# Sixteen attention projections of a decoder layer moved into paired products of the gate stage

## The chip, the cores and the metric

The kernel runs on one core of one Trainium2 chip. The metric is the device time of one execution in microseconds (us). Before the change the median of three runs is 1890.29 us (1889.86 to 1890.33); the execution that was profiled took 1890.18 us, and its span, from the first to the last instruction of the trace, is 1888.4 us.

## The reference, cut to what matters

One layer of a hybrid decoder for 1024 prompt tokens and 64 sample tokens (8 sequences of 8). All branches come from one projection of the normalised input, `xn @ w_in`, 1024 x 13312.

```python
D_MODEL = 1024; SEQ = 1024; DEC_BATCH = 8; DEC_SEQ = 8
A_PATTERNS = ((128, 1), (512, 4), (2048, 16))      # (window, dilation)
A_GROUPS = 3; A_HEADS = 4; A_HEAD_DIM = 128
xn = rmsnorm(x, norm_pre)
z = jnp.einsum('bld,dn->bln', xn, w_in)
aq, ak, av, ag, bq, bfg, bi, bg, cu, cg, mg = split_in(z)
...
for g, (win, dil) in enumerate(A_PATTERNS):
    q, k, v = aq[:, :, g], ak[:, :, g], av[:, :, g]
    o, lse = dilated_attn_prompt(q, k, v, dil, win // dil)
    ...
w_grp = jax.nn.softmax(jnp.stack(lses, axis=0), axis=0)
y_a = (sum over g of w_grp[g] * outs[g]) * silu(ag)
...
gates = jax.nn.sigmoid(mg.reshape(b, L, 3, D_MODEL))
merged = gates[:, :, 0] * (y_a @ w_br_a) + gates[:, :, 1] * (y_b @ w_br_b) + gates[:, :, 2] * (y_c @ w_br_c)
return x + rmsnorm(merged @ w_out, norm_post), ...
```

The keys and values of the last tokens are outputs too (`kv128_p` and so on), row by row.

## The kernel before, in words

Everything is kept feature by token: 128 features in the partitions, 1088 tokens (1024 prompt, 64 sample) in the columns. A **unit** is a projection of 128 features for all tokens. Each fp32 product is made of three: high part times high part, low times high, high times low (`x_hi`, `x_lo`, `w_hi`, `w_lo`).

A unit is projected in one of two ways.

- **Directly** (`Conveyor.project`, L236): three chunks of 384, 384 and 320 columns, 24 matmuls each (8 blocks of the 1024 inputs, three products), 72 in all. SP loads the unit's weights (`load`, L200) into one of two slots, POOL splits them (L207, L209), PE projects, ACT empties the chunk's PSUM bank.
- **In pairs** (gate stage, L573): two units as seven products of half the inputs and half the columns (`ORDER`), each 2 x 12 matmuls of 272 columns, 168 in all for two units. Sums of the inputs are made once, those of the weights by DVE for every pair (`w_sums`, L731); POOL splits them (L507, L509); ACT (`copy`, L612) and DVE (L768, L775, L781) put the products together. The bank of the fifth product `r = 4` goes on to take the last, `r = 6`: PE starts on it only after DVE's add (L781). The two finished rows go to DRAM (`gates_d`) from ACT's queue. Ten pairs, all of them merge gates, closed by a sigmoid, are made so.

The stages follow each other: norm, gate stage, attention (four heads), the recurrent branch, pooling, merging. The change touches the gate stage and the attention stage.

In **attention** each head has ten units, all direct: numbers 0, 2, 4 are queries of groups one to three, 1, 3, 5 keys, 6, 7, 8 values, 9 the gate (`COLS`, L1754; the buffers they land in are `DST`, L1756: four feature buffers `qk`, in turn). PE's order is written out by hand (L1922 to L1981): unit 1, unit 2, **score stage one** (`scores(0)`, `k_rows(0)`), units 3, 4, **stage two**, units 5, 6, **stage three**, and then the chunks of units 7 and 8, one by one, between transposes of the sample's cached keys (`keys_t`, L1940), their scores (`key_scores`, L1950) and value rows; unit 9; then probabilities times values (L2027 to L2045), between which the next head's unit 0 is projected. A score stage is 8 score products (L1887) into a ring of three PSUM banks, and transposes of the key rows (L1896 to L1915) into the same ring; it first waits until ACT has emptied the last chunk of its keys (`emptied`, L1881). DVE adds the mask (L2193), finds the maximum (L2210, L2213: `scores_max`) and copies the key rows (L2220, L2233 to L2240), which frees the ring's banks; the cached keys' transposes use the ring next. Before it copies a group's key rows DVE waits until the rows of the group before have left for DRAM (`krow_out`, L2227). ACT empties chunks (L2081 to L2092, the tokens sorted into 1, 4 or 8 classes by dilation), makes exponentials (`exps`, L2104) and issues the key and value rows' DMAs (`rows_out`, L2114 to L2122). SP's queue is in order too: weights, cached keys and values (`load_rows`, L1797 to L1799), statistics, group weights.

## Time and profile before

| | us |
|---|---|
| median of three runs | 1890.29 |
| the profiled execution | 1890.18 |
| its span | 1888.4 |
| TensorE matmuls (PE), busy | 1855.9 (98%) |
| VectorE (DVE), busy | 823.6 (44%) |
| GpSimd (POOL), busy | 523.1 (28%) |
| ScalarE (ACT), busy | 388.6 (21%) |
| mean granted TensorE clock | 0.997 of full speed |

The profile's page gives for each engine its busy time, for groups of like instructions their number, the mean of one and what ended the idle time before them. Matmuls overlap in the trace and their ends are modelled: what a stream of them costs is read from the start of one piece to the start of the next. A timeline row is: start, duration, engine, line, operation, out<-in, shape, count, and in brackets the idle time before it and what ended it.

### The profile page before, as it was taken

The numbers are of one execution on the slowest core, as the hardware profiler recorded it, in microseconds if no ns is written. First come the engines' busy times: TensorE is split into PE (matmuls) and PEld (weight loads), VectorE is DVE, ScalarE is ACT, GpSimd is POOL, SyncE is SP. The second block draws the span as 40 slices with busy tenths as digits, with TensorE's granted clock in tenths as the row PEclk, the third lists the DMA queues.
The fourth block names the chain that finished last, engine by engine and source line by source line (L and its number), as shares of the span: only waits on it lengthen the run. The fifth ranks groups of instructions, "written<-read, shape, count | busy, mean of one in ns | idle before, by whom it ended". The sixth has DMA issues, their size and how long they took to land. (4 is left out here: it accounts for less than half of the span.)

```text
span 1888.4 us, 34540 instructions
## 1 busy us (share of the span) xinstructions
PE 1855.9 (98%) x13888; PEld 1783.9 (94%) x13888; DVE 823.6 (44%) x1390; ACT 388.6 (21%) x929; POOL 523.1 (28%) x354
## 2 busy tenths in 40 slices
PE   7999999999999999999999999999999999999998
PEld 6999999999999999999999999999999999999997
DVE  8723311331231233124175576566466375426623
ACT  6322222211221221221101101101101123213321
POOL 1466643212212221221221122112212233336400
PEclk9999999999999999999999999999999999999999
DMA  5332224243143233414211111112202134656622
GB/s 168 113 106 93 93 92 119 53 111 109 47 96 97 78 64 100 114 44 98 85 46 58 46 56 58 58 44 69 63 28 70 36 118 157 205 168 220 186 76 89
DMA packets 245169, 176.14 MB, mean 93 GB/s; under 512 B 35789, under 2 KB 226637, under 8 KB 245068
## 3 DMA queue, kind: packets, MB, share of 16 engines
q1 hardware_dynamic: 205036, 132.51, 24.8%
q10 hardware_dynamic: 40032, 42.15, 6.4%
q8 instruction: 80, 1.31, 0.3%
q14 instruction: 21, 0.17, 0.0%
HBM read 131.83 MB, written 42.79 MB: 92 GB/s over the span
## 5 line engine op out<-in xcount | busy, mean ns | idle before, releaser
L236 PE MATMUL psum<-x_hi,w_hi 128*128 128x384 f32 (+1 forms) x2208 | 728.5, 335 | 6.2 <-PEq L129 3.8
L236 PE MATMUL psum<-x_lo,w_hi 128*128 128x384 f32 (+1 forms) x2208 | 712.2, 327 | 0.0
L207 POOL CAST w_hi<-w_raw 128x1024 fp32r<-128x1024 f32 (+1 forms) x108 | 120.5, 1116 | 1139.2 <-PE psum L236 883.9
L236 PEld LDWEIGHTS psum<-x_hi,w_hi 128*128 128x128 f32 x2208 | 415.9, 188 | 19.9 <-issue 13.9
L236 PEld LDWEIGHTS psum<-x_lo,w_hi 128*128 128x128 f32 x2208 | 416.4, 189 | 0.0
L236 PE MATMUL psum<-x_hi,w_lo 128*128 128x384 f32 (+1 forms) x2208 | 412.0, 326 | 0.0
L236 PEld LDWEIGHTS psum<-x_hi,w_lo 128*128 128x128 f32 x2208 | 370.5, 188 | 0.0
L209 POOL TENSOR_TENSOR w_lo<-w_raw,w_hi 128x1024 fp32r<-128x1024 f32 (+1 forms) x108 | 262.5, 2430 | 8.6
L2081 ACT ACTIVATE a_feature<-psum 128x384 f32<-128x384 f32 (+1 forms) x100 | 45.2, 452 | 349.6 <-PE psum L236 349.6
L2193 DVE TENSOR_TENSOR a_prob<-psum,band 128x128 f32<-128x128 f32 (+1 forms) x64 | 21.5, 378 | 200.1 <-PE psum L1887 198.9
L1399 PEld LDWEIGHTS psum<-b_q_decayed,b_k_decayed 128*64 128x64 f32 x1584 | 51.3, 138 | 12.9 <-issue 8.4
L236 PE MATMUL psum<-m_y_lo,w_hi 128*128 128x384 f32 (+1 forms) x192 | 61.3, 330 | 0.0
L236 PE MATMUL psum<-m_y_hi,w_hi 128*128 128x384 f32 (+1 forms) x192 | 60.9, 328 | 0.0
L1544 DVE COPY_PREDICATED b_att<-b_level,psum 64x256 f32<-64x256 int32 (+2 forms) x136 | 58.7, 431 | 2.3
L1399 PE MATMUL psum<-b_q_decayed,b_k_decayed 128*64 128x32 f32 x1584 | 56.6, 224 | 0.7
L573 PE MATMUL psum<-g_sum_hi,w_hi 128*128 128x272 f32 x320 | 53.2, 288 | 1.7 <-DVE x_rows L781 1.7
L250 ACT ACTIVATE c_ext<-psum 128x384 f32<-128x384 f32 (+1 forms) x69 | 31.2, 471 | 114.1 <-PE psum L236 114.1
L573 PE MATMUL psum<-g_sum_lo,w_hi 128*128 128x272 f32 x320 | 52.9, 287 | 0.0
L573 PE MATMUL psum<-g_sum_hi,w_lo 128*128 128x272 f32 x320 | 52.8, 287 | 0.0
L612 ACT ACTIVATE x_rows<-psum 128x272 f32<-128x272 f32 x80 | 31.6, 398 | 101.7 <-PE psum L573 101.7
L573 PEld LDWEIGHTS psum<-g_sum_hi,w_hi 128*128 128x128 f32 x320 | 45.0, 188 | 1.9 <-DVE x_rows L781 1.9
L573 PEld LDWEIGHTS psum<-g_sum_hi,w_lo 128*128 128x128 f32 x320 | 45.0, 188 | 0.0
(284 smaller groups left out, 2503.9 us busy)
## 6 DMA issues: line engine op xcount, KB each, us to landing
w_raw<-in_w_in SPq DMA_DIRECT2D x94, 512.0 KB, 4.0
gate_rows<-x_rows ACTq DMA_DIRECT2D x20, 544.0 KB, 2.7
s_cached<-in_cache_kv_w SPq DMA_DIRECT2D x128, 64.0 KB, 2.5
s_cached<-in_cache_kv_w SPq DMA_DIRECT2D x64, 128.0 KB, 2.4
spare<-branch_outputs SPq DMA_DIRECT2D x13, 544.0 KB, 6.2
a_feature<-group_weights SPq DMA_DIRECT2D x12, 512.0 KB, 5.8
c_gate<-gate_rows SPq DMA_DIRECT2D x11, 544.0 KB, 4.8
c_gate_raw<-gate_rows SPq DMA_DIRECT2D x11, 544.0 KB, 4.0
```

The costliest lines, as they stand in the source:

```text
L207: pool.tensor_copy(w_hi[:, s, 0:nko, :], w_raw[:, s, 0:nko, :]).then_inc(self.hi_ready, 1)
L209: pool.tensor_tensor(w_lo[:, s, 0:nko, :], w_raw[:, s, 0:nko, :], w_hi[:, s, 0:nko, :].bitcast(F32), ALU.subtract)\
L236: mm = pe.matmul(psum[:, c, 0:n], w[:, s, k, :], x[:, k, t0:t0 + n], start=step is first, stop=step is last)
L250: act.activation(dst[:, t0:t0 + n], psum[:, c, 0:n], func).then_inc(self.bank_free, 1)
L573: mm = pe.matmul(bank(n, r, j), ring(w, m)[:, k, :], piece(x, j)[:, k, :], start=(r in (0, 1, 3) and at == 0), stop=(at == len(steps) - 1) ...
L612: return act.activation(dst, bank(n, r, j), func).then_inc(copied, 1)
L1399: mm = pe.matmul(bank[r:r + HP, b * wq:(b + 1) * wq], kr[:, t0 + r:t0 + r + HP], second(q[:, t0 + r:t0 + r + HP], n), start=True, stop=True)
L1544: ins = dve.copy_predicated(dst, msk, src)
L2081: ins = act.activation(by_class(DST[j][:, 0:SEQ], g)[:, :, t0 // STEP[g]:end // STEP[g]], psum[:, c, 0:end - t0].rearrange("p (m r) -> p r ...
L2193: ins = dve.tensor_tensor(prob[:, a:a + w], ps_, mask, ALU.add)
```

## The change

Units 2, 4, 5 and 6 of every head, sixteen in all (queries of groups two and three, keys of group three, values of group one), are no longer projected in the attention stage. The gate stage makes them as eight more pairs (`PAIRS` 18, `ROWS`), with no sigmoid, sorted into classes as they are put together (`add`, and ACT's last copy), and writes 16 more rows to `gate_rows`. In attention SP loads each row back (`row`) into the feature buffer in which the unit stood, ACT copies the sample's queries and keys out of it (`sample_of`), and PE waits for the row (`ready`). PE's order becomes unit 1, stage one, unit 3, stage two, chunk 0 of unit 7, stage three, and then as before without that chunk. SP's order is new, and the cached keys (`keys_in`) are loaded later.

```diff
-            PAIRS = 10
+            GATE_PAIRS, PAIRS = 10, 18
             HK, HN, N = KO // 2, NT // 2, NT // 4
             ORDER = (0, 3, 1, 2, 5, 4, 6)
-            SHIFT = 66
+            SHIFT = 7 * PAIRS - 4
...
+                ROWS = ((COL_AQ + GROUP, 1), (COL_AQ + 2 * GROUP, 2), (COL_AK + 2 * GROUP, 2), (COL_AV, 0),)
...
+                def by_class(n, x, t0, end):
+
+                    step = (1, 4, 8)[ROWS[(n - GATE_PAIRS) // 2][1]] if n >= GATE_PAIRS else 1
+                    return x[:, 0:SEQ].rearrange("p (r m) -> p r m", r=step)[:, :, t0 // step:end // step]
...
+                def in_order(n, x, w):
+
+                    step = (1, 4, 8)[ROWS[(n - GATE_PAIRS) // 2][1]] if n >= GATE_PAIRS else 1
+                    return x[:, 0:w].rearrange("p (m r) -> p r m", r=step)
...
+                            if n < GATE_PAIRS:
...
+                            else:
+                                at = ROWS[(n - GATE_PAIRS) // 2][0] + (n - GATE_PAIRS) % 2 * 2 * P
...
                             act.wait_ge(summed, 6 * n + 4)
-                            act.activation(outs[0], outs[0], ACT.Sigmoid).then_inc(closed, 1)
-                            act.wait_ge(closed, 2 * n + 2)
+                            if n < GATE_PAIRS:
+                                act.activation(outs[0], outs[0], ACT.Sigmoid).then_inc(closed, 1)
+                                act.wait_ge(closed, 2 * n + 2)
                             act.dma_start(gates_d[2 * n + 2], outs[0]).then_inc(out[0], 16)
...
+                            if n < GATE_PAIRS:
...
+                            else:
+                                for j in range(2):
+                                    product_done(act, n, 6, j)
+                                    act.activation(by_class(n, outs[1], j * N, (j + 1) * N), in_order(n, bank(n, 6, j), N),
+                                                   ACT.Copy).then_inc(copied, 1)
                             act.wait_ge(copied, 8 * n + 8)
...
                             act.dma_start(gates_d[2 * n + 3], outs[1]).then_inc(out[1], 16)
...
+                        def add(dst, t0, n, r, j, kept):
+                            if n < GATE_PAIRS:
+                                ins = dve.tensor_tensor(dst[:, t0:t0 + N], bank(n, r, j), kept, ALU.add)
+                            else:
+                                w = min(N, SEQ - t0)
+                                ins = dve.tensor_tensor(by_class(n, dst, t0, t0 + w), in_order(n, bank(n, r, j), w),
+                                                        in_order(n, kept, w), ALU.add)
+                                if w < N:
+                                    ins = dve.tensor_tensor(dst[:, SEQ:NT], bank(n, r, j)[:, w:N], kept[:, w:N], ALU.add)
+                            ins.then_inc(summed, 1)
...
-                                dve.tensor_tensor(outs[0][:, j * N:(j + 1) * N], bank(n, 3, j), kept1[j], ALU.add)\
-                                    .then_inc(summed, 1)
+                                add(outs[0], j * N, n, 3, j, kept1[j])
...
-            UNITS, MISC = 10, 48
+            UNITS, MISC = 6, 48
...
+                FROM_ROWS = (2, 4, 5, 6)
+                HERE = [j for j in range(len(COLS)) if j not in FROM_ROWS]
+                AT = {j: n for n, j in enumerate(HERE)}
+                sample_ready = sem("a_sample_ready", scope)
+                row_in = {j: sem(f"a_row_in{j}", scope) for j in FROM_ROWS}
...
+                            sp.wait_ge(y_ready, h + 1)
+                            sp.sem_inc(cv.held_sp, 1)
+                            row(2)
+                            weights(3)
+                            sp.wait_ge(scores_max, h * AG + 1)
+                            sp.sem_inc(cv.held_sp, 1)
+                            row(4)
+                            sp.wait_ge(krow_ready, h * 6 + 1)
+                            sp.sem_inc(cv.held_sp, 1)
+                            row(5)
+                            weights(7)
+                            sp.wait_ge(s_o_done, h + 1)
+                            sp.sem_inc(cv.held_sp, 1)
+                            keys_in(0)
+                            keys_in(1)
+                            sp.wait_ge(scores_max, h * AG + 2)
+                            sp.sem_inc(cv.held_sp, 1)
+                            row(6)
+                            weights(8)
+                            for b in range(4):
+                                load_rows(sp, kv[VC[b]], b, 1, hd, v_in[b])
+                            weights(9)
                             cv.load(sp, h * UNITS + UNITS, 0, after[0])
...
+                            def ready(j):
+                                if j in FROM_ROWS:
+                                    pe.wait_ge(row_in[j], h * 16 + 16)
+                                else:
+                                    cv.emptied(pe, u + AT[j])
...
                             def scores(g):
-                                cv.emptied(pe, u + U_K[g])
+                                ready(U_Q[g])
+                                ready(U_K[g])
...
                             unit(1)
-                            unit(2)
                             scores(0)
                             k_rows(0)
                             unit(3)
-                            unit(4)
                             scores(1)
                             k_rows(1)
-                            unit(5)
-                            unit(6)
+                            chunk(7, 0)
+                            pe.wait_ge(sample_ready, h + 1)
                             scores(2)
                             k_rows(2)
...
-                            chunk(7, 0)
                             keys_t(0)
                             keys_t(1)
                             chunk(7, 1)
...
+                            def sample_of(j):
+                                act.wait_ge(row_in[j], h * 16 + 16)
+                                new = DST[j][:, SEQ:NT]
+                                if j in U_Q:
+                                    g = U_Q.index(j)
+                                    own_queries(g, new)
+                                    return act.activation(qh[:, g, :], new, ACT.Copy)
+                                return act.activation(kh[:, U_K.index(j), :], new, ACT.Copy)
...
                             unit(1)
-                            unit(2)
+                            sample_of(2)
                             unit(3)
                             exps(0)
                             act.wait_ge(krow_ready, h * 6 + 1)
                             rows_out(0, 0, krow, krow_out)
-                            unit(4)
-                            unit(5)
+                            sample_of(4)
+                            sample_of(5).then_inc(sample_ready, 1)
                             exps(1)
                             act.wait_ge(krow_ready, h * 6 + 2)
                             rows_out(1, 0, krow, krow_out)
-                            unit(6)
                             chunk(7, 0)
                             exps(2)
                             chunk(7, 1)
...
```

How the order of the instructions moves, at two places. First PE around score stage three of the first head, before (L1887 are the scores, L1898 and L1896 the key rows, L236 the chunks, L1940 the transposes of the cached keys):

```order
L236 MATMUL psum<-x_hi,w_lo 128x320 x8
L1887 MATMUL psum<-a_feature 128x128 x8
L1898 MATMUL psum<-ident,a_feature 128x128 x8
L1896 MATMUL psum<-ident,s_k 64x128
L236 MATMUL psum<-x_hi,w_hi 128x384
```

and with the change (the same lines are L1954, L1965, L1963 and L2005; the piece begins with the end of stage two, L1977 and L1982, and the rows left out are the middle of one chunk):

```order
L1977 MATMUL psum<-ident,a_feature 128x128 x4
L1982 MATMUL psum<-ident,s_k 64x128
L236 MATMUL psum<-x_hi,w_hi 128x384
...
L236 MATMUL psum<-x_hi,w_lo 128x384 x8
L1954 MATMUL psum<-a_feature 128x128 x8
L1965 MATMUL psum<-ident,a_feature 128x128 x8
L1963 MATMUL psum<-ident,s_k 64x128
L2005 MATMUL psum<-ident,s_cached 128x128 x8
L236 MATMUL psum<-x_hi,w_hi 128x384
```

The chunk that stood between the key rows and the cached keys' transposes now stands ahead of the stage, and the transposes follow the key rows at once.

Second, SP's queue in the last head after the cached keys, before (L200 are weights, L1797 to L1799 cached keys or values, L1826 and L1829 the statistics):

```order
L1797 DMA s_cached<-in_cache_kv_w 128x128
L1798 DMA s_cached<-in_cache_kv_w 128x2x128
L1799 DMA s_cached<-in_cache_kv_w 128x1x128
L200 DMA w_raw<-in_w_in 128x8x128 x4
L1826 DMA stat_rows<-a_stats 512x2x2
L1829 DMA stat_rows<-a_stats 1024x1x2
```

and with the change (L1850 is the load of a row, L1831 to L1833 the cached keys and values; left out are the other cached values):

```order
L1831 DMA s_cached<-in_cache_kv_w 128x128
L1832 DMA s_cached<-in_cache_kv_w 128x2x128
L1833 DMA s_cached<-in_cache_kv_w 128x1x128
L1850 DMA a_feature<-gate_rows 128x1088
L200 DMA w_raw<-in_w_in 128x8x128
L1831 DMA s_cached<-in_cache_kv_w 128x128
...
L200 DMA w_raw<-in_w_in 128x8x128 x2
L1883 DMA stat_rows<-a_stats 512x2x2
```

The row of unit 6, the weights of unit 8 and the cached values now stand behind all the cached keys, and behind a wait for stage two's maximum.

## Rows read from the trace of the kernel before

**Rows 1.** The page, part 1, busy time by engine.

```profile
PE 1855.9 (98%) x13888; PEld 1783.9 (94%) x13888; DVE 823.6 (44%) x1390; ACT 388.6 (21%) x929; POOL 523.1 (28%) x354
```

**Rows 2.** Timeline, PE, first head: unit 2 begins; stage one begins.

```profile
289.81 0.34 PE L236 MATMUL psum<-x_hi,w_hi 128*128 128x384 f32 x1
...
301.68 3.41 PE L1887 MATMUL psum<-a_feature 128*128 128x128 f32 x16
```

**Rows 3.** Timeline, ACT, gate stage: the same instruction of two pairs in turn.

```profile
175.32 1.11 ACT L659 ACTIVATE x_rows<-x_rows 128x1088 f32<-128x1088 f32 x1 [3.02 <-DVE x_rows L775]
...
196.32 1.11 ACT L659 ACTIVATE x_rows<-x_rows 128x1088 f32<-128x1088 f32 x1 [3.02 <-DVE x_rows L775]
```

**Rows 4.** Timeline, ACT: the last copy out of unit 1's last chunk.

```profile
290.29 0.22 ACT L2092 ACTIVATE s_k<-psum 128x64 f32<-128x64 f32 x1
```

**Rows 5.** Timeline, ACT and PE: a bank emptied by ACT; the matmul that waited for it.

```profile
911.33 0.49 ACT L250 ACTIVATE b_forget_new<-psum 128x384 f32<-128x384 f32 x1 [30.66 <-PEq L1802]
...
911.96 0.41 PE L236 MATMUL psum<-x_hi,w_hi 128*128 128x384 f32 x1 [1.14 <-ACT b_forget_new L250]
```

**Rows 6.** Timeline, DVE and PE: a bank added by DVE; the matmul that waited for it.

```profile
71.99 0.43 DVE L781 TENSOR_TENSOR x_rows<-psum,x_rows 128x272 f32<-128x272 f32 x1
...
72.48 0.39 PE L573 MATMUL psum<-g_sum_hi,w_hi 128*128 128x272 f32 x1 [1.71 <-DVE x_rows L781]
```

**Rows 7.** Timeline, PE and DVE: stage three, unit 7's chunk 0, the cached keys' transposes.

```profile
355.72 1.95 PE L1887 MATMUL psum<-a_feature 128*128 128x128 f32 x16
...
358.52 0.41 PE L236 MATMUL psum<-x_hi,w_hi 128*128 128x384 f32 x1
...
359.67 0.69 DVE L2220 COPY a_k_rows<-psum 128x512 f32<-128x512 f32 x1
...
362.76 1.03 PE L1940 MATMUL psum<-ident,s_cached 128*128 128x128 f32 x8
363.55 0.42 PE L236 MATMUL psum<-x_hi,w_hi 128*128 128x384 f32 x1
```

**Rows 8.** Timeline, PE and DVE: stage two begins; the next chunk; DVE's maximum.

```profile
328.86 2.78 PE L1887 MATMUL psum<-a_feature 128*128 128x128 f32 x16
...
331.94 0.42 PE L236 MATMUL psum<-x_hi,w_hi 128*128 128x384 f32 x1
...
334.18 0.17 DVE L2213 TENSOR_SCALAR a_stats<-a_max 128x8 f32<-128x8 f32 x1
```

**Rows 9.** Timeline, ACT: stage two's first exponential; the issue of its key rows' second DMA.

```profile
344.44 0.40 ACT L2104 ACTIVATE a_prob<-a_prob,a_stats 128x128 f32<-128x128 f32 x1
...
346.30 0.60 ACTq L2122 DMA_DIRECT2D out_kv_s<-a_k_rows  x1
```

**Rows 10.** DMA issues at 346 us, then at 401 to 404 and at 406 us: count, KB, us to landing.

```profile
out_kv_s<-a_k_rows ACTq DMA_DIRECT2D x1, 32.0 KB, 2.3
...
a_feature<-group_weights SPq DMA_DIRECT2D x3, 512.0 KB, 5.0
w_raw<-in_w_in SPq DMA_DIRECT2D x2, 512.0 KB, 8.2
...
out_kv_s<-a_v_rows ACTq DMA_DIRECT2D x1, 32.0 KB, 7.0
```

**Rows 11.** Timeline, PE, first matmul of the last stage; then a window (PE, PEld, DVE, ACT, POOL, PEclk).

```profile
1573.83 0.41 PE L236 MATMUL psum<-x_hi,w_hi 128*128 128x384 f32 x1 [2.61 <-PEq L129]
...
1574.90:1578.20 3.30, 3.30 (x12) 3.30 (x11) 3.07 (x3) 2.20 (x3) 0.50 (x1) 0.50 0.97 328
```

**Rows 12.** Timeline, DVE and PE, gate stage: the add of `r = 4`; `r = 6` begins.

```profile
197.41 0.44 DVE L781 TENSOR_TENSOR x_rows<-psum,x_rows 128x272 f32<-128x272 f32 x1 [1.12 <-PE psum L573]
...
198.63 0.67 PE L573 MATMUL psum<-g_sum_hi,w_hi 128*128 128x272 f32 x4
```

**Rows 13.** Groups by line and shape, ACT: copies that sort into classes; plain copies.

```profile
L2081 ACT ACTIVATE a_feature<-psum 128x384 f32<-128x384 f32 x47 | 23.0, 490 | 168.6 <-PE psum L236 168.6
...
L250 ACT ACTIVATE a_feature<-psum 128x384 f32<-128x384 f32 x6 | 2.9, 490 | 57.9 <-PE psum L236 57.9
```

More of the change, by code:

```diff
@@ L780, in _ @@
                                 product_done(dve, n, 4, j)
[L781 to L782 removed]
+                                add(outs[1], HN + j * N, n, 4, j, kept5[j])
                             if n == 0:
@@ new lines, in row, with weights @@
+                            def row(j, dst=None):
+                                dst = DST[j] if dst is None else dst
+                                sp.dma_start(dst[:, :], gates_d[bass.ds(h + (22 + AH * FROM_ROWS.index(j)), 1), :, :]
+                                             .rearrange("o p t -> p (o t)")).then_inc(row_in[j], 16)
+                            def weights(j):
+                                cv.load(sp, h * UNITS + AT[j], AT[j] % 2, col(w_in, h * P + COLS[j]))
+                            sp.wait_ge(y_ready, h + 1)
@@ L2086, in chunk @@
                                     if j in U_Q:
-                                        act.wait_ge(q_own_clear, 1)
-                                        for r in range(2):
-                                            act.activation(diagonal(qown[:, g, r * 4 * QB:(r + 1) * 4 * QB]),
-                                                           new[:, r * QB:(r + 1) * QB].rearrange("p (b t) -> p b t", t=TB),
-                                                           ACT.Copy)
+                                        own_queries(g, new)
                                     ins = act.activation(qh[:, g, :] if j in U_Q else kh[:, g, :] if j in U_K else
@@ L2153, in head @@
                             for c in range(NCH):
-                                cv.empty(act, u + U_G, c, gate, ACT.Sigmoid, raw=graw)
+                                cv.empty(act, u + AT[U_G], c, gate, ACT.Sigmoid, raw=graw)
                             act.wait_ge(krow_ready, h * 6 + 5)
```

56 lines of the change are left out of this document (27 added, 29 removed).

## The prediction, made before the changed kernel ran

> **What bounds the kernel now.** I read the busy times first: PE has matmuls in flight for 98% of the span, every other engine for less than half [rows 1]. So a change is worth what it does to PE's stream: the matmuls it takes out or puts in, and the waits that it opens in a stream that hardly has any. Then I read the timeline of PE in the first head, for what a unit costs from start to start [rows 2], and of the gate stage for the same of a pair [rows 3]. Last come the places where PE would meet a wait: the end of unit 1 [rows 4], the rows on what PE does after such a wait [rows 5, 6], and stages two and three with DVE beside them [rows 7, 8].
>
> The sum is made against the profiled execution, 1890.18 us (span 1888.4 us and 1.8 us around it), 0.1 us below the median of the three runs.
>
> **What is taken out.** Unit 2 starts at 289.81 and stage one right behind it at 301.68 [rows 2]: 11.87 us for 72 matmuls. Four units of four heads leave attention: 16 x 11.87 = 189.9 us of PE.
>
> **What is put in.** The same ACT instruction of two pairs in turn starts at 175.32 and 196.32 [rows 3]: a pair costs 21.00 us, with PE as the bound. Eight pairs are 168.0 us. The seven products save an eighth of the matmul columns; in the time they save 2.74 us of two units' 23.74, a little less than an eighth, since the shorter matmuls cost more per column. Gross saving: 189.9 - 168.0 = **21.9 us**.
>
> In the new pairs ACT's sigmoids go, which only ACT did. DVE's adds change shape: from the four- and eight-class groups the operands are read with a step of 4 or 8, and the last piece takes a second, short add. PE waits on an add soonest at `r = 6`: the add of `r = 4` runs from 197.41 to 197.85 and PE comes to `r = 6` at 198.63 [rows 12], 0.78 us later. So an add may take 1.2 us, 2.8 times what it takes now, before it costs anything. ACT's copies out of PSUM that sort into classes take 490 ns, and plain ones of the same size 490 ns [rows 13]: a step costs nothing there, and I take nothing for the adds. The Trainium skill speaks against this: by "SBUF — State Buffer", section "Door 1: The DMA port swizzle", an access pattern that enters a new 16-byte line with each fp32 element pays a penalty, and that holds for these adds' SBUF operand. No row here has such an operand on DVE. By the row the adds stay at 0.44 us, by the rule they grow; the sum changes by neither until they pass 1.2 us, and the case beyond is a rival below.
>
> **What is opened: the keys' last copy, twice a head.** Stage one now follows unit 1 directly, stage two unit 3; before, a unit of 11.87 us lay between. The stage waits until ACT has emptied the last chunk. For unit 1 the next PE work started at 289.81 [rows 2], while ACT's last copy ended at 290.29 + 0.22 = 290.51 [rows 4]. From the end of such a copy (911.82) to the matmul that waited (911.96) it is 0.14 us [rows 5]. So PE would start at 290.65 and loses 0.84 us. Eight times: 6.7 us. As bounds: the copy cannot be hidden, so at least 0.5 us each; above, 1.0.
>
> **What is opened: the ring in stage three, once a head.** PE starts stage three at 355.72 and is through with scores and key rows at 358.52 [rows 7]. DVE's first copy of the key rows, which frees the bank that the cached keys' transposes need, ran from 359.67 to 360.36 [rows 7]. Before, unit 7's chunk 0 (358.52 to 362.76) hid this; now that chunk stands ahead of the stage. After an add by DVE ended (72.42) the matmul that waited started 0.06 us later [rows 6]. So the first set of transposes starts at 360.42. Two sets take 0.79 us [rows 7], 0.4 each. The second needs DVE's second copy: 0.69 more, 361.05, start at 361.11, end at 361.51. Unhindered the end would be 358.52 + 0.79 = 359.31. Loss 2.2 us, in four heads **8.8 us**.
>
> **What DVE itself may wait for.** It copies group three's key rows only when group two's have left for DRAM. Counted from stage two's start (328.86): the maximum is there at 5.5 [rows 8], ACT's exponentials begin, and the second of the two writes is issued 1.86 later [rows 9], at 7.4. Stage three starts after stage two's 3.08 and the chunk's 4.24, at 7.3 [rows 7, 8], and DVE wants to copy 3.95 later, at 11.3. In the trace of before the write took 2.3 us [rows 10]: 9.7, in time. But now one 544 KB row and one 512 KB weight load are issued in the same microsecond. Where three loads of 512 KB and two of weights had just been issued, such a write took 7.0 us [rows 10]: 14.4, which is 3.1 late. I take two fifths of the way, for two loads in place of five: 4.2 us, 11.6, 0.3 late, 1.2 us for four heads. Both ends (0 and 3.1 a head) stay for the range.
>
> **Edits at no cost.** The rows and weights that are loaded behind stage one's maximum have unit 3 and stage two (11.87 + 3.08 us) to land, twice the 7.0 us of the slowest write above [rows 2, 8, 10]. ACT's `sample_of` copies are a few of 0.2 us [rows 4], behind stage one's exponentials and within stage two and the chunk; if they were late, `sample_ready` would hold stage three. SP issues the statistics behind four cached values' loads now, but exponentials and loads both start sooner against stage three; the stretch from there to the probabilities loses a 4.24 us chunk and gains 2.2, so 2 us of slack go there, and DVE's pass over the gate is next in line.
>
> **Sum.** -21.9 + 6.7 + 8.8 + 1.2 = -5.2 us: 1890.2 - 5.2 = **1885.0 us**, span 1883.2.
>
> **The rivals.**
> (a) *The clock falls in the third wait.* After 2.61 us of idle PE the granted clock was 0.50, that is 1.2 instead of 2.4 GHz, for 3.3 us [rows 11]; after 1.71 us [rows 6] the following matmuls were not slowed. Here PE is idle for some 1.8 us between short transposes, nearer the second row, yet with thin work on both sides. A stretch of 3.3 us at half clock costs 1.65 us: 1886.7 with one head, 1888.3 with two, 1891.6 with all four. By the Trainium skill ("TensorE: Matmul & The Clock Gate", section "HAM oscillation — how this bites in real kernels") a wait that recurs in a loop can put the engine back to half clock each time; the rows bear it out for the longer wait alone.
> (b) *The key rows' writes land late.* If they take the 7.0 us of [rows 10], DVE is 3.1 us late in each head: -21.9 + 15.5 + 12.4 = +6.0, **1896.2, slower than before**. It decides from 5.5 us between issue and landing (1.6 late, break-even); beyond 6.4 us the kernel is measurably slower. For it: all 24 cached-key loads and a row now lie in the queue ahead. Against it: those key loads are paced by their issue, not a backlog as in [rows 10].
> (c) *The strided adds are four times as long*, 1.76 us: 0.6 late at `r = 6`, twice in each of six pairs, 7 us: 1892.
> (d) *The waits are shorter.* With 0.5 us for the keys' copies, 1.9 for the ring and no late write: -21.9 + 4.0 + 7.6 = -10.3, 1879.9. The stated bounds allow it, but the rows give no reason why the copies should be quicker.
> That the change does not do what it says is not among them: the order of both stages was read, and the number of matmuls follows.
>
> **How the numbers follow.** Forecast, with writes from in time to 0.6 late (1883.8 to 1886.2): 0.50. Rival (a): 0.23. Rival (b), with writes from one microsecond late: 0.13. (c): 0.04. (d): 0.10. A measurement of this kernel tells 0.2%, 3.8 us, from no change: faster is below 1886.4, slower above 1894.1. Faster: the forecast, (d), and a little of (c) with smaller stalls: 0.60. Slower: the far end of (b) and (a) and (b) together: 0.08. The rest, most of (a) and half of (b), is 0.32. The range: 1881.5 leaves out the far end of (d), 1891.0 all four heads of (a) and the upper half of (b), together a little under 2 in 10.
>
> **What would show it.** Pairs 11 to 18 at 21.0 us each from start to start, with no idle PE in front of `r = 6`. In each head PE idle in front of stages one and two, ended by ACT's `L2152` copies, about 0.84 us of stream each, and in front of the cached keys' transposes, ended by DVE's key-row copy, about 2 us. DVE's first key-row copy of stage three right behind its maximum: if it has a gap ended by the DMA of group two's key rows, (b) is at work. A clock row of 0.50 in attention would be (a). The forecast is wrong if attention shrinks by less than 170 us, or if the new pairs take longer than 22 us.

## The result, and the profile of the changed kernel

The changed kernel takes 1892.44 us (median of 14 runs, 1888.13 to 1897.92); the kernel before 1888.79 (14 runs, 1887.88 to 1890.36). The ratio is 1.0018, 95% interval 1.0011 to 1.0026: a little slower where 5 us less were forecast, and outside the range. The first thing to see is the spread: 10 us between runs, 2.5 us before. The profiled execution, 1890.27 us with a span of 1888.1, is one of the quicker runs.

The page, part 1, for [rows 1]:

```profile
PE 1837.7 (97%) x14080; PEld 1762.2 (93%) x14080; DVE 885.2 (47%) x1486; ACT 393.2 (21%) x941; POOL 582.4 (31%) x434
```

PE's matmuls take 18.2 us less than before (1855.9), but the span only 0.3 us: PE waits for the rest. The gate stage is as forecast. The same copy by ACT in two new pairs in turn (timeline, ACT), for [rows 3]:

```profile
284.49 0.40 ACT L686 ACTIVATE x_rows<-psum 128x272 f32<-128x272 f32 x1 [7.09 <-PE psum L587]
...
305.49 0.40 ACT L686 ACTIVATE x_rows<-psum 128x272 f32<-128x272 f32 x1 [7.09 <-PE psum L587]
```

21.00 us a pair, with no idle PE. Attention is not. A window over it in the kernel before, then in this one (length, then PE's busy time):

```profile
277.88:911.96 634.08, 630.70 (x4388) 610.49 (x4389) 165.47 (x379) 121.90 (x404) 137.08 (x80) 1.00 0.34 87
```

```profile
446.00:912.87 466.87, 445.84 (x3236) 422.57 (x3237) 166.45 (x379) 100.98 (x352) 82.45 (x48) 1.00 0.52 118
```

It shrinks by 167.2 us where the forecast had 173.2 (189.9 less 16.7) and named less than 170 as a sign of being wrong: PE is idle for 21 us of the stage, not 3. The mean busy share of the 16 DMA engines goes from 0.34 to 0.52 (the last but one figure): much the same 55 MB (87 GB/s for 634 us, 118 for 467) now pass in three quarters of the time. PE's waits in this stage (L236 left out; total us, times, longest):

```profile
...
PE psum L2005 <- DVE a_k_rows L2295: 10.3, 4, 4.0
...
PE psum L1954 <- issue: 2.5, 4, 0.6
PE psum L1954 <- ACT s_k L2152: 2.5, 4, 0.6
PE psum L2015 <- DVE s_k_feature L2321: 2.2, 2, 1.6
```

`L1954` is the start of stages one and two (0.63 us of idle each, foreseen). `L2005` is the wait of the cached keys' transposes, called the **third wait** below: 1.86, 2.57, 1.86 and 4.03 us in the four heads (counted 0 to 3). `L2015` was not foreseen: the last key scores, 0.67 us in head 0 and 1.57 in head 2.

Head 3, timeline of SP, ACT, DVE and PE, for [rows 7, 9]:

```profile
828.12 0.52 SPq L1850 DMA_DIRECT2D a_feature<-gate_rows  x1
...
828.61 0.62 ACTq L2192 DMA_DIRECT2D out_kv_p<-a_k_rows  x1
828.75 0.38 SPq L200 DMA_DIRECT2D w_raw<-in_w_in  x1
...
829.27 0.66 ACTq L2198 DMA_DIRECT2D out_kv_s<-a_k_rows  x1
...
833.19 0.17 DVE L2288 TENSOR_SCALAR a_stats<-a_max 128x8 f32<-128x8 f32 x1
...
835.55 1.48 DVE L2295 COPY a_k_rows<-psum 128x512 f32<-128x512 f32 x3 [2.19 <-DMA out_kv_s<-a_k_rows]
...
836.39 1.55 PE L2005 MATMUL psum<-ident,s_cached 128*128 128x128 f32 x8 [4.03 <-DVE a_k_rows L2295]
```

This is rival (b) at work in one head: DVE has its maximum at 833.36 and could copy stage three's key rows, but the second part of group two's write is out until some 835.5 (829.27 and the 6.2 us below), so 2.19 us pass (0.73 in head 1, none in heads 0 and 2). Just ahead of the write's first part SP has issued row 6 (`L1850`), and between its two parts unit 8's weights (`L200`). How long the same writes took in head 0 and in head 3 (DMA issues, KB each, us to landing):

```profile
out_kv_p<-a_k_rows ACTq DMA_DIRECT2D x1, 256.0 KB, 3.0
...
out_kv_s<-a_k_rows ACTq DMA_DIRECT2D x1, 32.0 KB, 3.0
```

```profile
a_feature<-gate_rows SPq DMA_DIRECT2D x1, 544.0 KB, 4.2
w_raw<-in_w_in SPq DMA_DIRECT2D x1, 512.0 KB, 6.3
out_kv_p<-a_k_rows ACTq DMA_DIRECT2D x1, 256.0 KB, 6.2
...
out_kv_s<-a_k_rows ACTq DMA_DIRECT2D x1, 32.0 KB, 6.2
```

And rival (a) behind it. Windows of 3.4 us after the third wait in head 1 and in head 3 (the figure behind POOL's count is the granted clock):

```profile
603.20:606.60 3.40, 3.40 (x22) 3.22 (x23) 1.93 (x4) 1.66 (x10) 0.74 (x1) 1.00 1.11 272
837.60:841.00 3.40, 3.40 (x14) 3.40 (x13) 1.03 (x2) 0.00 (x0) 1.14 (x1) 0.57 0.87 242
```

In head 1 it stays at 1.00, in head 3 it is 0.5 for most of the window, that is 1.2 GHz. Half of 3.4 us is 1.7; from head to head such a fall costs 1.5 us (e8 below). The clocks averaged over whole runs go from 0.992 to 0.997 here; 14 runs average 0.995.

The unforeseen wait at the last key scores (timeline, SP and DVE, head 0):

```profile
492.48 0.55 SPq L1833 DMA_DIRECT2D s_cached<-in_cache_kv_w  x1
493.39 2.66 SPq L200 DMA_DIRECT2D w_raw<-in_w_in  x2
496.38 0.79 SPq L1883 DMA_DIRECT2D stat_rows<-a_stats  x1
...
508.46 0.17 DVE L2342 TENSOR_TENSOR a_least<-a_stats,a_stats_by_token 128x8 f32<-128x8 f32 x1 [6.12 <-DMA a_stats_by_token<-stat_rows]
...
511.11 1.29 DVE L2321 COPY s_k_feature<-psum 128x512 f32<-128x512 f32 x2 [0.22 <-DVE a_weight L2356]
```

SP sends the statistics 14.1 us after stage three begins (482.32), against 11.0 before (355.72 to 366.75), behind twelve loads of cached values and two of weights. DVE waits 6.12 us for them, and the copies of the last cached keys stand behind that in its program.

### The profile page after: what moved, and what is told of

Same layout as the page of the kernel before. It is cut to its first block and busy times, and to the rows that moved or that the text cites. A ratio compares the mean times of both kernels' runs of the same rounds, so it can differ in the third digit from the quotient of the medians.

```text
span 1888.1 us, 35249 instructions
## 1 busy us (share of the span) xinstructions
PE 1837.7 (97%) x14080; PEld 1762.2 (93%) x14080; DVE 885.2 (47%) x1486; ACT 393.2 (21%) x941; POOL 582.4 (31%) x434
## 5 line engine op out<-in xcount | busy, mean ns | idle before, releaser
L236 PE MATMUL psum<-x_hi,w_hi 128*128 128x384 f32 (+1 forms) x1824 | 604.6, 336 | 6.4 <-PEq L129 3.9
L236 PE MATMUL psum<-x_lo,w_hi 128*128 128x384 f32 (+1 forms) x1824 | 588.4, 327 | 0.0
L236 PEld LDWEIGHTS psum<-x_hi,w_hi 128*128 128x128 f32 x1824 | 343.9, 189 | 19.9 <-issue 14.4
L236 PEld LDWEIGHTS psum<-x_lo,w_hi 128*128 128x128 f32 x1824 | 344.2, 189 | 0.0
L236 PE MATMUL psum<-x_hi,w_lo 128*128 128x384 f32 (+1 forms) x1824 | 341.1, 326 | 0.0
L236 PEld LDWEIGHTS psum<-x_hi,w_lo 128*128 128x128 f32 x1824 | 306.1, 188 | 0.0
L523 POOL TENSOR_TENSOR w_lo<-x_rows,w_hi 128x512 fp32r<-128x512 f32 x61 | 81.8, 1341 | 4.9
L587 PEld LDWEIGHTS psum<-g_sum_lo,w_hi 128*128 128x128 f32 x576 | 80.7, 188 | 0.0
L587 PE MATMUL psum<-x_hi,w_hi 128*128 128x272 f32 x432 | 72.0, 289 | 1.1 <-ACT x_rows L626 0.5
L587 PE MATMUL psum<-x_lo,w_hi 128*128 128x272 f32 x432 | 72.1, 289 | 0.0
L587 PE MATMUL psum<-x_hi,w_lo 128*128 128x272 f32 x432 | 71.9, 288 | 0.0
```

The costliest lines, as they stand in the source:

```text
L236: mm = pe.matmul(psum[:, c, 0:n], w[:, s, k, :], x[:, k, t0:t0 + n], start=step is first, stop=step is last)
L523: pool.tensor_tensor(ring(w_lo, m), source(n, r), ring(w_hi, m).bitcast(F32), ALU.subtract)\
L587: mm = pe.matmul(bank(n, r, j), ring(w, m)[:, k, :], piece(x, j)[:, k, :], start=(r in (0, 1, 3) and at == 0), stop=(at == len(steps) - 1) ...
```

## The experiments

Two theories: **A**, the third wait, with a write that lands late by another amount in each run (A1) and a clock that falls behind it (A2); **C**, SP's order holds up the chain of statistics and group weights. B and D, and the rivals, are in the expectations. The runs were taken on several chips, on which the median of the kernel before lies between 1888.8 and 1890.0 us; every ratio is to the kernel before on the run's own chip. Line numbers shift by a few from kernel to kernel.

**e1: group two's key rows in another buffer,** that of the third value rows, which is free until DVE fills it with them.

```
- rows_out(1, 0, krow, krow_out)
+ rows_out(1, 0, vrow[2], krow1_out)
- dve.tensor_copy(krow[:, 1:TILES:2, :], ...
+ dve.tensor_copy(vrow[2][:, 1:TILES:2, :], ...
```

> Group two's key rows are put into a buffer of their own, so DVE's copy of stage three's key rows no longer waits for their write to DRAM. Theory A (the changed kernel's time varies because that write lands late by another amount in each run, and the clock falls after the longer waits): the wait in front of the cached keys' transposes is 1.86 us in all four heads, as in heads 0 and 2 of the changed kernel's trace; without the 2.9 us of lateness in heads 1 and 3 and the 1.7 us of half clock in head 3 the profiled 1890.27 becomes 1885.7, and with a clock fall later in the program as in some runs of the kernel before, the median is 1885.5 to 1887.5, all runs within 3 us of each other. Theory B (the clock falls already after the 1.86 us wait, whatever the writes do): the median stays at 1889 or above and the clocks of the runs still lie between 0.992 and 0.996.

Measured: 1890.73 us (11 runs, 1887.97 to 1898.07), ratio 1.0014 (1.0005 to 1.0024). The third wait is 1.85 us in all four heads, so the late write is gone, but the median fell by 1.7 us only, the clocks lie at 0.993 to 0.996, and the runs are still 10 us apart. So A1 is not what makes the spread, and theory B holds. Windows of this run, one per head, the granted clock again behind POOL's count:

```profile
488.50:491.90 3.40, 3.40 (x13) 3.40 (x12) 0.64 (x2) 0.87 (x6) 0.40 (x1) 0.50 1.14 291
604.60:608.00 3.40, 3.40 (x12) 3.40 (x11) 0.70 (x2) 0.93 (x6) 1.57 (x2) 0.50 1.00 234
720.60:724.00 3.40, 3.40 (x12) 3.40 (x11) 0.88 (x2) 1.10 (x6) 1.13 (x2) 0.50 1.10 273
836.70:840.10 3.40, 3.40 (x13) 3.40 (x12) 0.94 (x2) 1.16 (x7) 2.80 (x2) 0.50 1.07 276
```

The clock falls behind a wait of 1.85 us, in every head of this execution; in the changed kernel's own trace it did not fall behind waits of 1.86 and 2.57 us (windows from 487.1, 603.2 and 717.9: 1.00). So A2 does not need the late write, and does not come each time.

**e2: DVE copies the last cached keys ahead of the weights.** `key_features(6)` and `(7)` go in front of the wait for the statistics.

> DVE copies the last two sets of cached keys ahead of the weights of the groups, which wait for the statistics from DRAM. Theory A (in heads 0 and 2 the statistics came back late and PE's last key scores waited 0.67 and 1.57 us for the copies queued behind them): no wait is left in front of the last key scores, and the median falls by 1.5 to 3.5 us against 1892.4, to 1889 to 1891, with the spread between runs as wide as it was. Rival (the weights that now come later are late for the probabilities' pass): a wait of 1 to 2 us on the group weights in front of the first probabilities' transposes, and no gain.

Measured: 1891.94 us (12 runs, 1888.03 to 1896.45). No wait is left at the last key scores, but the 1.5 to 3.5 us expected did not come: the 0.5 us gained is below what these runs can tell. In its trace the fold of the samples waits 0.44 us once, for DVE's first pass with the group weights: behind the one joint of the chain stands the next.

**e3: PE works through the third wait.**

```
- mm = pe.transpose(bank[0:NS, 0:P], sample, ident[:, :])
+ for _ in range(times):
+     mm = pe.transpose(bank[0:NS, 0:P], sample, ident[:, :])
...
- rows(src, M_K[g], sample)
+ rows(src, M_K[g], sample, 18)
```

> Behind stage three's key rows PE repeats the last transposition of 64 samples 17 times into the same bank, some 1.9 us, so that it works through most of the wait in place of idling; DVE's copies take that bank last. Nothing is taken out and nothing becomes ready sooner. Theory A (a part of the loss is the clock that falls after the wait: the 14 clocks of the changed kernel average 0.995 against 0.997, two falls of 3.4 us at half clock, 3.4 us in all): the idle in front of the cached keys' transposes falls to below 0.5 us where the write is in time, the clocks rise to 0.996 to 0.997 and the median falls by 2 to 4 us, to 1888.4 to 1890.4. Rival (late writes alone make the difference): the clocks and the median stay, 1891.5 to 1893.

Measured: 1891.40 us (11 runs, 1889.07 to 1895.65). In the profiled run the clock stays at 1.00 through all of attention, yet the median falls by 1.0 us, not by 2 to 4: PE meets the statistics instead and waits 5.1 us in three heads at the last key scores. Inconclusive alone: what is saved at the first wait is lost at the second.

**e4: every chunk one place earlier.** Chunk 1 of unit 7 stands ahead of the cached keys, chunk 2 of unit 8 ahead of the last key scores.

```
+ chunk(7, 1)
  keys_t(0)
  keys_t(1)
- chunk(7, 1)
+ chunk(7, 2)
...
+ chunk(8, 2)
  key_scores(6).then_inc(s_scores_done, 1)
...
- chunk(8, 2)
  v_rows(1)
```

> Each chunk of units 7 and 8 from the second on goes one place earlier: a chunk lies again between stage three and the cached keys' transposes, and the last key scores come one chunk later. Theory A (the third wait with its late writes and clock falls, and the wait of the last key scores, are the whole of the loss): no wait is left at either place; against the profiled 1890.27 the waits' 8.7 us, the lateness of 2.9, the half clock of 1.7 and the 2.2 at the last key scores go: 1874.8, median 1874 to 1877, runs within 3 us. Rival (DVE or ACT is late for another step as soon as PE comes sooner): a new wait ahead of the key scores or of the sample probabilities, and 1878 or above.

Measured: 1882.48 us (6 runs, 1879.27 to 1886.67), ratio 0.9963 (0.9949 to 0.9977). The third wait is gone whole, also the 8.8 us that the forecast had for it, but the 1874 to 1877 us expected were missed and the rival, a new wait, came. The runs part by their clocks: three at 0.999 take 1879.3 to 1880.6 us, three at 0.995 to 0.997 1884.4 to 1886.7. New waits in attention:

```profile
...
PE psum L2084 <- DVE s_o_rows L2398: 4.4, 3, 1.9
...
PE psum L2015 <- DVE s_k_feature L2321: 1.5, 2, 1.0
```

`L2084` is the fold: PE waits for DVE, DVE for the group weights' loads. That is theory C's chain.

**e5 and e6: the statistics ahead in SP's queue,** in the changed kernel and in e4.

```
- for b in range(4): load_rows(sp, kv[VC[b]], b, 1, hd, v_in[b])
- weights(9)
- cv.load(sp, h * UNITS + UNITS, 0, after[0])
  sp.wait_ge(exp_done, h * AG + AG)
  ...
+ weights(9)
  sp.wait_ge(stats_out, h * 32 + 32)
  ...
+ for b in range(4): load_rows(sp, kv[VC[b]], b, 1, hd, v_in[b])
+ cv.load(sp, h * UNITS + UNITS, 0, after[0])
  sp.wait_ge(keys_used, h + 1)
```

> SP sends the statistics ahead of four cached values' loads and the next head's weights; all else as changed. Theory C (a chain of transfers decides beside the third wait: statistics out, back, weights of the groups out, back; in the changed kernel SP issues the statistics 14.1 us after stage three begins, against 11.0 in the kernel before, because twelve loads and a wait for a weight slot stand ahead, and they land up to 10 us later): the statistics leave some 7 us after stage three begins, no wait is left in front of the last key scores or of the fold of the samples, and the median falls by 2 to 4 us against 1892.4, to 1888.4 to 1890.4, still with a spread from late key-row writes and clock falls. Rival (the third wait is all): median 1891.5 to 1893.

> The chunks one place earlier, as in e4, and the statistics ahead in SP's queue. Theory C: of e4's 1884.4 (profiled run) the waits at the last key scores (0.96 and 0.53) and at the fold (1.22, 1.31 and 1.89) go, and the fall of the clock behind the longest of them (1.7 us): 1876.8; median 1874.5 to 1877.5, all runs within 3 us. Rival (the spread of e4 comes from elsewhere): median 1880 or above, runs 7 us apart.

Measured: e5 1891.75 us (11 runs, 1890.17 to 1893.34), e6 1888.04 (11 runs, 1882.47 to 1893.21): e6 is 5.6 us slower than e4. Both expectations failed. The last key scores no longer wait, but the fold does, up to 4.17 us. Why, in e6's head 0 (timeline, DVE and SP):

```profile
507.09 0.32 DVE L2355 TENSOR_TENSOR a_weight<-a_group_exp,a_denominator 128x8 f32<-128x8 f32 x3
```

```profile
515.75 0.55 SPq L1833 DMA_DIRECT2D s_cached<-in_cache_kv_w  x1
516.54 2.14 SPq L1901 DMA_DIRECT2D group_weights<-a_weight  x3
```

```profile
541.00 0.69 DVE L2392 TENSOR_TENSOR a_prob_t<-psum,a_feature 128x512 f32<-128x512 f32 x1 [9.10 <-DMA a_feature<-group_weights]
```

DVE has the weights at 507.4; SP issues them at 516.54, because the loads that I had moved behind the statistics now stand in front of them. Out and back, the weights reach DVE at 541.0.

**e7 and e8: all causes out but the third wait itself,** e1 with e5's order; in e7 PE is busy in the wait as in e3, in e8 it idles.

> The third wait is left where it is, but all that makes it vary is taken out: group two's key rows in a buffer of their own (e1), PE busy through the wait (e3), statistics ahead (e5). Theory A and C together (the forecast's two waits stand, and late writes, the clock and the statistics' chain are the rest): e1's profiled 1889.35 less its four stretches at half clock of 1.7 us each is 1882.6; median 1881.5 to 1884.5, all runs within 3 us, clocks 0.997 to 0.999. Rival (something else in the changed kernel costs 4 us or more): 1886 or above.

> As e7, but PE idles in the third wait (1.86 us in every head). Theory A with the clock falling after that wait in some heads of some runs: each fall costs 1.7 us, so the runs lie between 1882 and 1890 with clocks of 0.993 to 0.998, the slower ones with the lower clocks, median 1884 to 1888, 1.5 to 4 us above e7. Rival (only waits longer than 1.86 us bring the clock down): as e7, 1881.5 to 1884.5, clocks 0.997 to 0.999.

Measured: e7 1888.14 us (11 runs, 1885.44 to 1890.65), e8 1889.42 (11 runs, 1886.78 to 1893.00). Both levels were missed. e7's trace shows why, the reason of e6: it waits 5.2 us at the fold. e8's trace gives the price of a fall of the clock. Stage one of heads 1, 2 and 3 (PE), and the clock after the third wait of heads 1 and 2:

```profile
574.83 0.35 PE L1954 MATMUL psum<-a_feature 128*128 128x128 f32 x1 [0.64 <-ACT s_k L2153]
...
691.07 0.35 PE L1954 MATMUL psum<-a_feature 128*128 128x128 f32 x1 [0.64 <-ACT s_k L2153]
...
805.76 0.35 PE L1954 MATMUL psum<-a_feature 128*128 128x128 f32 x1 [0.64 <-ACT s_k L2153]
```

```profile
603.95:607.25 3.30, 3.30 (x13) 3.30 (x13) 1.38 (x2) 1.66 (x10) 0.88 (x1) 0.50 0.20 55
719.50:722.80 3.30, 3.30 (x21) 3.12 (x22) 1.91 (x4) 2.36 (x13) 0.45 (x1) 1.00 0.56 168
```

Head 1, with a fall, takes 116.24 us, head 2, with the same waits and none, 114.69: 1.55 us less. Both kernels are repeated below with a better order.

**e9 to e12: the whole chain first in SP's queue.** Statistics out and back, four cached values, the group weights as soon as DVE has them, then the rest. e9 is this on e4, e10 on e7 and e12 on e8 in place of e5's order, e11 on the changed kernel.

```
  sp.dma_start(where, wt[:, :, g], ...).then_inc(weights_out, 16)
+ cv.load(sp, h * UNITS + UNITS, 0, after[0])
+ sp.wait_ge(keys_used, h + 1)
...
+ for b in range(4, NB): load_rows(sp, kv[VC[b]], b, 1, hd, v_in[b])
  sp.wait_ge(weights_out, h * 48 + 48)
```

> As e4, and the whole chain of the statistics goes first in SP's queue: statistics out, back, four cached values' loads, then the weights of the groups out as soon as DVE has them, and only then the other four values' loads. In e6 the weights stood behind 24 loads and left at 516.54, 9 us after DVE had them. Theory C (SP's order holds up the weights, and the fold of the samples waits for them): the weights leave some 8 us sooner, no wait is left at the fold or at the last key scores, and e4's 1884.4 less those waits (5.9) and the clock fall behind one of them (1.7) is 1876.8: median 1875 to 1878, runs within 3 us. Rival (the transfers themselves are slow, whatever their place): waits of over 1 us at the fold remain, 1880 or above.

> As e7 (key rows of group two in a buffer of their own, PE busy in the third wait), with e9's order of SP in place of e5's. Theories A and C together: e7's profiled span of 1886.1 less its three waits at the fold (1.20, 2.22 and 1.78) is 1880.9, with 2.1 us around it 1883.0: median 1881.5 to 1884.5, runs within 3 us, clocks 0.997 to 0.999. That would be the forecast's sum (1885.0) without its late writes and with a clock fall less. Rival (a further cost in the new pairs or in attention): 1886 or above.

> The changed kernel with e9's order of SP alone. Theory C: no waits at the last key scores and the fold, those of the third wait stay (1.86 us, late writes of 0 to 2.2 us, clock falls): median 2 to 5 us below the changed kernel's 1892.4, 1887.4 to 1890.4, with the slower runs at the lower clocks. Rival (third wait alone): 1891.5 or above.

> As e10, but PE idles in the third wait (1.86 us in each head). Theory A with the clock falling behind that wait in some heads: 1.7 us for each, runs of 1881.5 to 1890 in the order of their clocks, median 1.5 to 5 us above e10. Rival (a wait of 1.86 us costs nothing but itself): as e10, within 1 us.

Measured: e9 **1877.91** us (5 runs, 1876.57 to 1878.04), ratio 0.9936 (0.9923 to 0.9950); e10 1884.03 (7 runs, 1881.79 to 1885.25), 0.9971 (0.9960 to 0.9982); e11 1891.28 (11 runs, 1888.20 to 1893.59), 1.0008 (0.9999 to 1.0017); e12 1887.22 (11 runs, 1885.00 to 1891.24), 0.9989 (0.9980 to 0.9998). e9, e10 and e12 came at the medians expected (e10 with runs 3.5 us apart, not 3, and clocks down to 0.996); e11 missed, its 1.2 us are less than 2 to 5. Yet neither key scores nor fold wait in any of the four traces. e12's waits in attention:

```profile
...
PE psum L2004 <- DVE a_k_rows L2296: 7.4, 4, 1.9
...
PE psum L1953 <- issue: 2.5, 4, 0.6
PE psum L1953 <- ACT s_k L2152: 2.5, 4, 0.6
```

So the medians part in three: from the changed kernel to e11 1.2 us (SP's order), from e11 to e12 4.1 (the write in time), from e12 to e10 3.2 (PE busy in the third wait). The last two steps compare runs taken on one chip. The first does not, and its 1.2 us are not told from nothing: e11's runs (1888.20 to 1893.59) lie within those of the changed kernel.

The traces say what is in the other two. Attention takes 465.52 us in e11's, 461.45 in e12's and 460.00 in e10's. Of the first 4.07 us, 2.8 are the late write (third waits of 10.2 us against 7.4); the rest is about one fall of the clock, two in e11 against one in e12. Of the 1.45 us from e12 to e10, that one fall is all. The profiled executions of e12 and e10 lie 5.1 us apart, since e12's has a fall in the last stage too (window 1569.7 to 1576.3: 0.50), as the kernel before has one there [rows 11]; how much of the 3.2 us by medians such falls elsewhere make is not shown. In e12 the times follow the clocks: seven runs at 0.996 to 0.998 take 1885.0 to 1887.7 us and one 1888.75, the three at 0.994 and 0.995 1889.8 to 1891.2.

Over all traces the clock falls in or behind the third wait in 15 of 32 heads where PE idles there (the changed kernel, e1, e2, e5, e8, e11, e12, e13) and in none of 12 where it works through (e3, e7, e10): 9 of the 24 waits of 1.85 us, 6 of the 8 longer ones. That is the best evidence for A2.

e9 is 11.7 us below the kernel before on its chip and 14.5 below the changed kernel, and its runs lie within 1.5 us; what is left there are two waits for cached values, 0.21 and 0.90 us.

**e13: why the write is late.** As e11, but row 6 and unit 8's weights are loaded later.

```
- sp.wait_ge(scores_max, h * AG + 2)
+ sp.wait_ge(krow_ready, h * 6 + 3)
...
  row(6)
  weights(8)
```

> As e11, but SP loads row 6 and unit 8's weights only when DVE has copied stage three's key rows. Theory D (the write of group two's key rows is late in the heads in which SP is through with the 24 cached-key loads early, so that row 6 of 544 KB, at 828.12, and weights of 512 KB, at 828.75, are issued around the write's 828.61 and 829.27; in head 0 they come at 484.12, behind the writes of 481.58 and 482.34): the writes land in 2.4 to 3.5 us in all four heads, the third wait is 1.86 us in each, and the median is that of e12, 1886 to 1889. Rival (the 24 loads ahead make the write late): heads 1 and 3 still wait 2.4 us and more, 1890.5 or above.

Measured: 1887.05 us (11 runs, 1883.47 to 1890.21), ratio 0.9988 (0.9979 to 0.9997), that is e12's time (ratio 0.9989) without a second buffer. Theory D holds: the write's second part lands in 3.6, 3.2, 2.7 and 2.3 us in heads 0 to 3. The third wait of all four heads, and the write of head 3:

```profile
PE psum L2003 <- DVE a_k_rows L2293: 7.4, 4, 1.9
```

```profile
out_kv_p<-a_k_rows ACTq DMA_DIRECT2D x1, 256.0 KB, 2.7
out_kv_s<-a_k_rows ACTq DMA_DIRECT2D x1, 32.0 KB, 2.3
```

The 24 cached-key loads still go ahead of it (the last is issued at 825.55, the write's parts at 826.90 and 827.53); what made it late was row 6 and the weights issued beside it. The Trainium skill ("DMA: Bandwidth & Descriptors", section "Issuing engines are not separate DMA queues") says that transfers started by different engines end up on the same 16 DMA engines and interleave; the trace agrees, 6.2 us with SP's two large loads beside ACT's write and 2.7 without.

**e14 and e15: the keys' last copies.** Both units ahead of stage one, every chunk two places on; e15 also loads unit 8's weights earlier.

> e9 with units 1 and 3 both ahead of stage one and every chunk two places on: chunk 0 of unit 7 between stages one and two, 1 between two and three, 2 ahead of the cached keys, unit 8's and the gate's first chunk after that; unit 7's weights are loaded right behind unit 3's. The forecast's term of 0.84 us at each of eight copies of the last keys (0.63 us of idle PE in the trace): no wait is left ahead of stages one and two, and the median falls against e9's 1877.9 by 5.0 to 6.7 us, to 1871 to 1873. Rival (the wait moves: unit 7's weights or the sample probabilities come late): waits of 1 us or more at another line in each head, 1875 or above.

> e14 with unit 8's weights loaded behind row 5, ahead of the 24 cached-key loads: in e14 they were issued at 495.48 and PE waited 11.31 us for their split, so that the keys' copies could not be priced. Theory (the forecast's term, 8 copies of 0.63 us of idle and 0.84 us of stream): no wait ahead of stages one and two, none of over 1 us elsewhere in attention, median 5.0 to 6.7 us below e9's 1877.9: 1871 to 1873. Rival (what is saved there is lost at another place, the cached values' loads or the sample probabilities): 1875 or above, with a wait at that place.

Measured: e14 1954.90 us (5 runs, 1949.23 to 1955.46), e15 1913.56 (5 runs, 1909.37 to 1922.15). Both failed. e14 waits for the split of unit 8's weights, whose load stands behind the 24 cached keys; e15 for cached values, loaded behind the group weights (first row e14, second e15):

```profile
PE psum L236 <- POOL w_hi L207: 46.1, 4, 13.0
```

```profile
PE psum L2073 <- DMA s_cached<-in_cache_kv_w: 19.8, 13, 5.4
```

The 0.63 us ahead of stages one and two do go in both (e15 has 1.03 and 0.32 us inside stage three of two heads, for DVE's key rows); what they are worth could not be measured, since larger waits took their place.

## Why the prediction was wrong

Attention shrank by 167.2 us and not by 173.2. The steps that failed are the last three below: one term too small, two put at nothing.

- **The gross saving** (21.9 us) held: 168.05 us for eight pairs (264.71 to 432.76), and attention's units gone.
- **The adds at no cost** held. An add of 272 columns takes 442 ns plain, also in the two new pairs that need no sorting, 645 to 652 at a step of 4 (two pairs) and 683 to 718 at a step of 8 (four pairs). The Trainium skill's rule on 16-byte lines ("SBUF — State Buffer", section "Door 1: The DMA port swizzle") is borne out in sign, 1.5 and 1.6 times as long; as both operands, in PSUM and in SBUF, have the step, the runs do not tell which of them costs it. PE's bound of 1.2 us is not reached and rival (c) did not occur.
- **The keys' last copy** (6.7 us) held: PE idles 0.63 us at each of eight places, and its stream is 0.80 us late.
- **The ring** (8.8 us) held where nothing else interferes: idle 1.86 us, first chunk at 488.09 in place of 485.91, 2.2 us.
- **Late writes** (1.2 us) failed in size. The step "I take two fifths of the way, for two loads in place of five" spread one mean over four heads. In the changed kernel's trace the write's second part takes 2.6 and 3.0 us where row 6 is issued 2.0 and 1.8 us behind it (heads 2 and 0), 4.6 where it comes 0.7 us behind (head 1), and 6.2 where it comes ahead (head 3): SP reaches row 6 at another moment in each head. The third waits hold 2.9 us of lateness (10.3 less four times 1.86) where the term had 1.2. By medians e11 to e12 gives 4.1 us and e11 to e13, on two chips, 4.2; in the traces that includes a fall of the clock more.
- **The clock** was left out of the sum, as rival (a) with a chance of 0.23, by the step "here PE is idle for some 1.8 us between short transposes, nearer the second row". That one row without a fall was no ground to put the term at nothing: waits of 1.85 us brought the clock down in all four heads of e1, and in 9 of 24 heads over all traces, at 1.5 us each. One fall stands in the changed kernel's trace; e12 to e10 gives 3.2 us by medians. The Trainium skill's sentence on a wait that recurs in a loop ("TensorE: Matmul & The Clock Gate", section "HAM oscillation — how this bites in real kernels") spoke for the rival, and the trace of e1 agrees, with shorter waits than the page's example; in other heads the same wait costs nothing but itself.
- **SP's statistics** were put among the edits at no cost: "2 us of slack go there, and DVE's pass over the gate is next in line". Wrong on both counts: the statistics leave 3 us later against stage three, and ahead of the gate stand the last key scores, whose copies are queued behind the wait on DVE. That is 2.2 us in the profiled run; by medians, 1.2 that are not told from nothing.

The sum is best read in the traces. Attention in e10, where all three are out (length first):

```profile
445.98:905.98 460.00, 451.52 (x3305) 428.13 (x3305) 168.72 (x379) 101.17 (x352) 81.99 (x48) 1.00 0.53 120
```

The changed kernel's 466.87 us are 6.9 more, nearly all of it named: 2.9 for late writes, 1.5 for one fall of the clock, 2.2 for the statistics. Against the kernel before, e10's attention shrinks by 174.1 us; the forecast without its 1.2 for late writes had 174.4. By whole times e10 is 5.6 us below the kernel before on its chip, where the forecast without that term had 6.4.

By medians the changed kernel and e10 lie 8.4 us apart, and the parts of 1.2, 4.1 and 3.2 us belong to the order in which the causes were taken out, for they shadow each other: in heads 1 and 3, held up by the late write, the last key scores found their statistics in time, and from e7 to e10, with the third wait out, SP's better order is worth 4.1 us (two chips). (The sum started from an execution of 1890.18 us; from the later median of 1888.79 it would have come to 1883.6, so that 8.8 us lie between forecast and measurement; 0.8 of them are still there in e10 and have no name.) So the three large terms were right, and the range was too narrow because (a) and (b) are not alternatives: both happen in one execution, and a third wait stands behind them.

## What to carry to other kernels

When a change shortens a loop on the bound engine, list every chain of transfers in the loop whose length does not shrink, and compare its end with the first reader: here attention's heads became 42 us shorter while the statistics and weights, out and back twice, took 41 us in head 0 (496.38 to 537.7) where they had taken 40 (366.75 to 406.4). Where such a chain shares an issuing queue with bulk loads, put the chain's step ahead of the loads, all its steps (e6 moved one and lost, e9 moved all and won). And when filler work is moved from one wait to another, see which of the two waits ends on a transfer: a wait ended by a neighbour engine had a fixed length here (1.85 us in each head of e1, e12 and e13), one ended by a write to DRAM did not, and behind either the clock may fall.

## What was not expected of the hardware

The granted clock fell to 0.50, 1.2 in place of 2.4 GHz, for 3.4 us behind idle times of only 1.85 us, four times in one execution (e1), while in another (the changed kernel's) it stayed at 1.00 behind idle times of 1.86 and 2.57 us; what decides was not found. With PE at work through the same wait, on transposes that nothing needs, it fell in none of 12 heads (e3, e7, e10). And a transfer of 32 KB that ACT issues took 2.3 to 3.6 us with SP's row and weights well behind it (the changed kernel, e13), and 6.2 us with them (some 1 MB) just ahead. Behind the three group weights, 4 KB each, and one load of 512 KB, a load of 64 KB took 17.4 us in e15 (issued at 520.1), several times what such loads take elsewhere (3.0 us, median of 128 in the changed kernel).
